# Second mixer: the recurrent branch and the forgetting attention, from two loops to one loop with a head of each

**Trace summary.** How to read it: one execution, slowest core, us unless ns; L and a number is a source line. 1 busy time by engine, 2 the same in 40 slices (tenths; PEclk the granted TensorE clock), 3 DMA queues, 4 the chain that set the end, 5 groups by cost and what they waited for, 6 DMA issues and landing times.

```text
span 3316.7 us, 32941 instructions
## 1 busy us (share of the span) xinstructions
PE 3100.7 (93%) x13526; PEld 2474.6 (75%) x13526; DVE 1099.7 (33%) x2055; ACT 1049.0 (32%) x1358; POOL 1258.9 (38%) x956
## 2 busy tenths in 40 slices
PE   7999988987999899998999879889999999989998
PEld 5888856864788688886888667776667877768886
DVE  6443054644322311005220267772221123142211
ACT  3222134224233322214222344443232234333221
POOL 2455422322037344443444322323233444344442
PEclk8999987988789999999999999999889999999999
DMA  6444211211014122221222211112122222212222
GB/s 255 189 184 174 102 64 44 77 39 39 8 64 140 64 102 89 102 96 70 94 97 102 76 61 64 51 52 76 51 76 77 91 102 88 89 64 102 96 95 76
DMA packets 42567, 296.76 MB, mean 89 GB/s; under 512 B 4657, under 2 KB 6961, under 8 KB 9522
## 3 DMA queue, kind: packets, MB, share of 16 engines
q1 hardware_dynamic: 37184, 263.47, 22.3%
q10 hardware_dynamic: 5234, 31.20, 2.4%
HBM read 292.55 MB, written 2.10 MB: 89 GB/s over the span
## 4 chain that ended last, share of the span: by engine, by line
PE 84%; DVE 7%; ACT 4%; issue 3%; DMA 1%; POOL 1%; ACTq 0%; SPq 0%; DVEq 0%
PE PS L208 21%; PE PS L209 21%; PE PS L210 21%; PE PS L1461 5%; PE PS L1487 1%; ACT WHI L181 1%; PE PS L1338 1%; PE PS L1309 1%; PE PS L1804 1%; DVE TR L355 1%; PE PS L1805 1%; PE PS L1173 1%; DMA RAW<-in_weights 1%; PE PS L452 1%; PE PS L230 1%
## 5 line engine op out<-in xcount | busy, mean ns | idle before, releaser
L194 POOL TENSOR_TENSOR WLO<-RAW,WHI 128x512 fp32r<-128x512 f32 x952 | 1258.7, 1354 | 2020.4 <-ACT WHI L181 2020.4
L208 PE MATMUL PS<-AHI,WHI 128*128 128x512 f32 x2088 | 834.8, 400 | 44.3 <-DVE ALO L364 18.5
L209 PE MATMUL PS<-ALO,WHI 128*128 128x512 f32 x2088 | 820.2, 393 | 0.0
L210 PE MATMUL PS<-AHI,WLO 128*128 128x512 f32 x2088 | 819.6, 393 | 0.0
L181 ACT ACTIVATE WHI<-RAW 128x2048 fp32r<-128x2048 f32 x238 | 454.8, 1911 | 526.9 <-DMA RAW<-in_weights 503.3
L208 PEld LDWEIGHTS PS<-AHI,WHI 128*128 128x128 f32 x2088 | 396.9, 190 | 140.5 <-issue 44.0
L209 PEld LDWEIGHTS PS<-ALO,WHI 128*128 128x128 f32 x2088 | 397.1, 190 | 87.1 <-issue 5.8
L210 PEld LDWEIGHTS PS<-AHI,WLO 128*128 128x128 f32 x2088 | 396.5, 190 | 84.1
L208 PE MATMUL PS<-HHI,WHI 128*128 128x512 f32 x704 | 274.0, 389 | 0.3 <-DVE MOD L460 0.3
L210 PE MATMUL PS<-HHI,WLO 128*128 128x512 f32 x704 | 273.9, 389 | 0.0
L209 PE MATMUL PS<-HLO,WHI 128*128 128x512 f32 x704 | 273.9, 389 | 0.0
(11 more groups left out here) (384 smaller groups left out, 3947.2 us busy)
## 6 DMA issues: line engine op xcount, KB each, us to landing
RAW<-in_weights SPq DMA_DIRECT2D x238, 1024.0 KB, 4.8
MW<-in_w_mod ACTq DMA_DIRECT2D x10, 2560.0 KB, 9.5
MWF<-in_w_mod SPq DMA_DIRECT2D x8, 1024.0 KB, 15.2
MW<-in_w_mod SPq DMA_DIRECT2D x1, 2560.0 KB, 29.2
X<-in_xT SPq DMA_DIRECT2D x1, 2048.0 KB, 14.2
out_xT<-X ACTq DMA_DIRECT2D x8, 256.0 KB, 2.0
MEMT<-in_memT ACTq DMA_DIRECT2D x1, 1024.0 KB, 5.2
MASKB<-in_consts ACTq DMA_DIRECT2D x1, 576.0 KB, 3.7
```

Of the source, the lines that this page charges most:

```text
L194: m = pool.tensor_tensor(WLO[:, n % SLOTS, cols], RAW[:, n % SLOTS, cols], WHI[:, n % SLOTS, cols].bitcast(F32), ALU.subtract)
L208: pe.matmul(out, WHI[:, slot, cols], hi, start=first, stop=False)
L209: pe.matmul(out, WHI[:, slot, cols], lo, start=False, stop=False)
L210: return pe.matmul(out, WLO[:, slot, cols], hi, start=False, stop=last)
```

**Old kernel.**

| what | us |
|---|---|
| median of 3 runs (3317.76 to 3326.62) | 3324.87 |
| the profiled execution | 3318.32 |
| its span | 3316.7 |
| PE busy | 3100.7 (93%) |
| POOL busy | 1258.9 (38%) |
| DVE busy | 1099.7 (33%) |
| ACT busy | 1049.0 (32%) |

**Reference program.**

```python
q_a, f_a, i_a, g_a, q_b, k_b, v_b, f_b, gates = jnp.split(h @ w_in[l], IN_OFFSETS, axis=-1)
o_a = rmsnorm(o_a.astype(x.dtype), hg_norm_g[l]) * jax.nn.silu(g_a)
y_a = o_a @ w_branch_a[l]
y_b = o_b.astype(x.dtype) @ w_branch_b[l]
y = (gate[:, :, 0] * y_a.astype(jnp.float32) + gate[:, :, 1] * y_b.astype(jnp.float32)).astype(x.dtype)
```

**Modification.** One loop over heads takes the place of the two. In iteration h each engine's list has the steps of recurrent head h and of attention head h, with the next heads' projections set between the pair products as whole groups of 24 matmuls. The pair products share one bank; `E` and `XC`/`SIG` have two buffers each; several tiles are reused in place (`SIG` holds queries and keys, `SIGG` the gate). ACT feeds four chunks per iteration. The f_b projection shares a chunk with the first head's v. The order of chunks follows. The norm of the recurrent output moves from the attention loop to the front of `gated_sum`, where the product with the recurrent branch waits for its pieces. `MEMSET`s of single columns are left out.

```diff
-    def gated_sum(m, rhs_a, rhs_b, SG, TZ, ZH, ZL, bias):
+    def gated_sum(m, rhs_a, rhs_b, SG, TZ, ZH, ZL, bias, first=None, ready_a=None):
...
                     linear(PS[:, f], slot, 0, P, A).then_inc(*g_mm.up(m, i, f))
+                    if first and i == 0 and f == 0:
+                        first[0]()
                     if i:
                         pe.wait_ge(*tz(m, i - 1, 1 - f))
-                    linear(PS[:, 3 - f], slot, D, P, rhs).then_inc(*u_mm.up(m, i, f))
+                    for q, x in enumerate(rhs):
+                        if ready_a and i == 0 and f == 1:
+                            pe.wait_ge(*ready_a(q))
+                        c = three(PS[:, 3 - f], slot, slice(D + q * P, D + (q + 1) * P), x, q == 0, q == len(rhs) - 1)
...
         def on_act():
+            if first:
+                first[1]()
             act.preload_act_table_set("sigmoid_and_others")
...
+            def pairs(h, o, left, right):
+                if o:
+                    pe.wait_ge(*e_mul(h, o))
+                    pe.wait_ge(*kept(h, o - 1))
...
+                    m = pe.matmul(PS[:, 2, cols], left[:, cols], right[:, cols], start=True, stop=True)
...
             n, slot = take()
-            linear(PS[:, 0], slot, 0, P, A).then_inc(*fb_mm.up())
+            for f in range(2):
+                linear(PS[:, 5 + f], slot, f * P, 2 * P, A).then_inc(*fqk_mm.up(0, f))
...
+            n, slot = take()
+            linear(PS[:, 3], slot, D, P, A).then_inc(*fb_mm.up())
+            linear(PS[:, 7], slot, 0, P, A).then_inc(*fv_mm.up(0))
...
+            turn_values(0)
...
+            for h in range(HG):
+                more = h < LAST
+                pairs(h, 0, SIG[h % 2][:, 1], SIG[h % 2][:, 0])
+                n, slot = take()
+                pe.wait_ge(*fqk_copy(h, 0))
+                linear(PS[:, 0], slot, 0, 2 * P, A).then_inc(*ig_mm.up(h, 0))
+                level(h, 1)
+                scores(h)
...
+                m.then_inc(*ks_turn.up(h))
+                linear(PS[:, 1], slot, P, 2 * P, A).then_inc(*ig_mm.up(h, 1))
+                level(h, 2)
...
+                m.then_inc(*i_turn.up(h))
+                if more:
+                    n, slot = take()
+                    linear(PS[:, 0], slot, 0, 2 * P, A).then_inc(*qf_mm.up(h + 1, 0))
+                level(h, 3)
...
+                m.then_inc(*st_mm.up(h))
+                if more:
+                    pe.wait_ge(*xg(h))
+                    linear(PS[:, 1], slot, P, 2 * P, A).then_inc(*qf_mm.up(h + 1, 1))
...
+                turn_weights(h)
+                level(h, 4)
+                if more:
+                    n, slot = take()
+                    pe.wait_ge(*f_pt(h, 2))
+                    linear(PS[:, 6], slot, 0, P, A).then_inc(*fv_mm.up(h + 1))
...
+                level(h, 5)
+                sum_values(h)
+                if more:
+                    n, slot = take()
+                    pe.wait_ge(*xc(h + 1))
+                    linear(PS[:, 0], slot, 0, 2 * P, A).then_inc(*fqk_mm.up(h + 1, 0))
+                level(h, 6)
+                if more:
+                    turn_values(h + 1)
+                    for q in range(DB // 2):
...
+                level(h, 7)
+                if more:
+                    for q in range(DB // 2, DB):
...
```

ACT's list of an iteration, with its four feeds (between the shown lines stand the exponentials for `KS`, `DEC` and `QS`, the copies of i, keys and turned v, and the square of the head before):

```diff
+            for h in range(HG):
+                level_exp(h, 1)
...
+                level_exp(h, 2)
+                feed()
...
+                level_exp(h, 3)
...
+                for i in ORDER:
...
+                level_exp(h, 4)
...
+                if h < LAST:
+                    feed()
+                level_exp(h, 5)
+                act.wait_ge(*xg(h))
+                sigmoid(("g", h), SIGG[:, :], XG[:, :])
+                for i in ORDER:
+                    act.wait_ge(*f_turn(h, bank_of(i)))
...
+                level_exp(h, 6)
+                if h < LAST:
+                    gates_of(h + 1)
+                    feed()
+                level_exp(h, 7)
+                if h < LAST:
+                    copy_v(h + 1)
+                    log_of(h + 1)
...
+                if h < LAST:
+                    feed()
+                    copy_qk(h + 1, 0)
+                    copy_turned_v(h + 1)
+                    copy_qk(h + 1, 1)
```

DVE's list, by levels. Behind level 0 stand `KS`, `QS` and the gated output of the head before, behind 1 the four masked minima, behind 2 `XG` and the four divisions, behind 3 the states, behind 4 the clip of the next head's q and f and the gate, behind 5 the keys of the next head and `PICKH`, behind 6 `OBL` and the running sum of the next head:

```diff
+            def level(h, o):
+                if o < 7:
+                    level_mul(h, o + 1)
+                keep(h, o)
+                if o < 6:
+                    level_sub(h, o + 2)
```

The norm at the gated sum, and the order of the chunks:

```diff
+        def norm_on_act():
+            act.wait_ge(*hg_sum())
...
+            for h in range(HG):
+                act.wait_ge(*to_gain(h))
+                act.activation(OAH[:, h], TO[:, h % 2], ACT.Copy).then_inc(*oa_hi.up(h))
...
     pair(q_a, f_a, 0)
-    chunk(blocks(np.pad(f_b, ((0, 0), (0, P - FOX)))))
+    pair(q_b, k_b, 0)
+    chunk(blocks(v_b[:, 0:P]), blocks(np.pad(f_b, ((0, 0), (0, P - FOX)))))
     for h in range(HG):
         pair(i_a, g_a, h)
         if h < HG - 1:
             pair(q_a, f_a, h + 1)
-    pair(q_b, k_b, 0)
-    for h in range(FOX):
-        chunk(blocks(v_b[:, h * P:(h + 1) * P]))
-        if h < FOX - 1:
+            chunk(blocks(v_b[:, (h + 1) * P:(h + 2) * P]))
             pair(q_b, k_b, h + 1)
```

More of the change, by code:

```diff
@@ L721, in on_dve @@
         def on_dve():
+            if first:
+                first[2]()
             for i in range(DB):
@@ L1477, in hgrn_on_pe @@
             n, slot = take()
-            linear(PS[:, 0], slot, 0, P, A).then_inc(*fb_mm.up())
-            freed[n] = fb_mm()
-            def pairs(h, o, left, right):
-                if o >= 2:
-                    pe.wait_ge(*kept(h, o - 2))
-                elif h:
-                    pe.wait_ge(*kept(h - 1, 6 + o))
-                for c in range(TT):
-                    m = pe.matmul(PS[:, 6 + o % 2, c * P:(c + 1) * P], left[:, c * P:(c + 1) * P],
-                                  right[:, c * P:(c + 1) * P], start=True, stop=True)
-                m.then_inc(*pair_mm.up(h, o))
@@ L1882, in fox_on_dve @@
[L1882 to L1896 removed]
+            dve.wait_ge(*fdec_act("ln"))
@@ new lines, in on_dve @@
+            dve.tensor_tensor(x_f, low_f, t_f, ALU.subtract).then_inc(*fdec.up("log"))
+            dve.wait_ge(*fdec("log"))
+            dve.memset(t_f, 1.0).then_inc(*fdec.up("one"))
+            dve.wait_ge(*fdec("one"))
+            dve.tensor_tensor_scan(low_f, t_f, x_f, 0.0, ALU.mult, ALU.add).then_inc(*fdec.up("sum"))
+            dve.wait_ge(*fdec("sum"))
+            dve.tensor_scalar(NEGC[0:FOX, :], low_f, -math.sqrt(P), None, ALU.mult).then_inc(*fdec.up("neg"))
+            dve.wait_ge(*bound_exp())
@@ new lines, in on_dve @@
+            dve.tensor_scalar(LB[:, :], LB[:, :], 1.0, None, ALU.add).then_inc(*bound.up("one"))
+            dve.wait_ge(*bound("one"))
+            dve.reciprocal(LB[:, :], LB[:, :]).then_inc(*bound.up("lb"))
+            dve.wait_ge(*bound("lb"))
+            dve.tensor_scalar(OML[:, :], LB[:, :], -1.0, 1.0, ALU.mult, ALU.add).then_inc(*bound.up("oml"))
+            dve.wait_ge(*bound("oml"))
+            dve.wait_ge(*fdec("neg"))
+            dve.wait_ge(*in_levels())
+            keys(0)
+            pick_head(0)
@@ new lines, in on_dve @@
+                if h:
+                    dve.wait_ge(*o_mm(h - 1))
+                dve.tensor_copy(STATE[:, 0], PS[:, 3, 0:P]).then_inc(*state.up(h, 0))
+                for c in range(1, TT - 1):
+                    dve.wait_ge(*state(h, c - 1))
+                    dve.scalar_tensor_tensor(out=STATE[:, c], in0=STATE[:, c - 1], scalar=DEC[:, c:c + 1],
+                                             in1=PS[:, 3, c * P:(c + 1) * P], op0=ALU.mult, op1=ALU.add) \
+                        .then_inc(*state.up(h, c))
@@ new lines, in on_dve @@
+                level(h, 4)
+                if h < LAST:
+                    clip(h + 1)
+                dve.wait_ge(*sig(("g", h)))
+                dve.tensor_tensor(SIGG[:, :], XG[:, :], SIGG[:, :], ALU.mult).then_inc(*gs.up(h))
+                level(h, 5)
+                if h < LAST:
+                    keys(h + 1)
+                    pick_head(h + 1)
+                level(h, 6)
+                dve.wait_ge(*fo_hi(h))
+                dve.tensor_tensor(OBL[:, h], PS[:, 5], OBH[:, h].bitcast(F32), ALU.subtract).then_inc(*fo_lo.up(h))
@@ new lines, in on_dve, with norm_on_pe @@
+                if h < LAST:
+                    scan(h + 1)
+                level(h, 7)
+                if h < LAST:
+                    level_sub(h + 1, 1)
+            weigh_out(LAST)
+        on_pe()
+        on_act()
+        on_dve()
+        OAH, OAL = at("OAH2", [P, DB, S], 64, F32R), at("OAL2", [P, DB, S], 80, F32R)
+        TO = at("TO", [P, 2, S], 110)
+        def norm_on_pe():
+            pe.wait_ge(*ssqo(LAST))
+            pe.matmul(PS[:, 7], ONES[:, :], SSQ[:, :], start=True, stop=True).then_inc(*hg_sum.up())
```

661 lines of the change are left out of this document (279 added, 382 removed).

**Forecast.** PE, 84% of the chain that ended last, was taken as the bound, with time saved only in its waits and slow clock. Gain 86.6 less 4 of waits and 20 of clock is 62.6: 3318.3 - 62.6 = 3256 us, range 3226 to 3295.

**Effect.** Faster: a run takes 2.7% less time than it did.

The kernel after takes 3232.04 us (median of four runs, 3229.88 to 3235.79), the kernel before beside it 3325.62. The ratio on record is 0.9731, 95% interval 0.9699 to 0.9763; the two medians alone give 0.9719. The forecast was 3256 in a range of 3226 to 3295, so the time lies in the range and 24 us under the forecast. It lies outside the favoured case's own range, 3245 to 3268; the case that came, the first rival's 3236, had been given 0.22. The profiled execution took 3233.09 us with a span of 3231.4, 85.3 less than before.

A forecast was written before the change was run, and what follows sets the result against it.

The forecast's parts named there:

- favoured case: Whole kernel: 3256 us with two to six clock falls in the scores, own range 3245 to 3268, chance 0.42.
- first rival: Scores: the clock never falls, so the kernel takes 3236 us; chance 0.22.
- PE's own work: One recurrent plus one attention head: 58.3 us at 2.4 GHz, unchanged; 11.3 us per pair of waits and slow clock winnable.
- The cover: Between pair products: projections or scores hide VectorE's 2.8 us of steps; 0.5 us of stalls left per iteration.
- The clock in the scores: Scores of the eight heads: four falls to the low clock at 5 us each, costing 20 us.
- The start: Start of the mixer: first pair product at about 1954, 5 us later than before, with 2 us of low clock behind.
- The last head: Last head without a following projection: five serial levels at some 3.9 us, first product at 2364, gated sum at 2406.
- The gated sum: Gated sum: PE waits 4.0 us for the third chunk, perhaps 1.7 of slow clock; 6.6 with the column sum.
- feed rival: Iteration's four feeds: each brings back a 2.6 us wait with 1.7 of slow clock, 17.4 per iteration; 3371 us, chance 0.07.
- the fall in all heads: Scores: the clock falls in all eight heads, so the kernel takes 3276 us; chance 0.13.
- VectorE as the bound: Loop: VectorE, slowed through POOL, pushes iterations to about 66 us instead of 61; 3296 us, chance 0.12.
- the feed that turns gain to loss: Iteration's feeds: returning waits make the kernel 53 us slower, 3371, with loss from the third such feed; chance 0.07.

The follow-up runs named there:

- e7b_pool_double: Kernel after, with each low part in the side by side loop computed twice on POOL, once into an unread scratch tile; 3235.98 us.
- e2_pause: Kernel after, with PICKH made only behind the copy of the head's second pair products, so TensorE stands still before the scores; 3285.34 us.
- e1_pick_early: Kernel before, with PICKH of the next attention head made right behind TO's gain of the present one; 3280.38 us.
- e6_old_two_fixes: Kernel before, with PICKH made early and one feed of the recurrent loop moved two levels later; ratio 0.9933 to the kernel before.
- e12_split_v: Kernel before with PICKH early, half the next values' projection set right ahead of the scores, and their turn between score blocks; 3278.74 us.
- e9_early_gate: Kernel after, with the gated sum's third-chunk feed early, first recurrent head's preparation earlier, and first gate projection spread over the last head's levels; 3227.94 us.
- e10_start: Kernel after with e9_early_gate's moves, plus VectorE's fills and mask copies earlier and one feed behind ScalarE's first pair exponential; 3214.07 us.
- e5_feed_first: Kernel after, with the feed of the gated sum's third weight chunk moved ahead of the recurrent branch's final norm on ScalarE; 3227.4 us.
- e3_scores_first: Kernel after, with the scores moved right behind the first pair products, ahead of a projection and the second pair products; 3241.44 us.
- e11_long_row: Kernel after, with output products, first pair products, scores, second pair products and turns in one row, both i projections behind; 3236.78 us.

**Why the prediction was right, and where it was not.**

**PE's own work, 58.3 us: right.** The first pair products of iterations 4 and 8 begin at 2131.08 and 2363.24, four iterations apart: 58.04 each. The terms hold one by one: from row to row of the fourth iteration, projections take 39.1 us, pair products 6.9, scores 5.8, transposes 2.1, weighted values 2.1, state and output 2.0. The gain of 11.3 us per pair came as reckoned, 11.6. Its split was off: the recurrent loop waited 30.6 / 8 = 3.8 us per head, not once 2.6.

**The cover: right, with more room than was given.** 0.5 us per iteration was set for stalls, 4 in all; PE had none in the seven iterations (408.37 of 408.37). VectorE was put at no more than 52 us busy, with 40 to 50 as a sign of being right, and is at 37.5, below both; the 17 us of delay beside POOL was a bound, and in that iteration only 23 of its 71 instructions meet POOL. e7b_pool_double shows that even 49.3 would do.

**The clock in the scores: the step that failed.** "I take four falls, 20 us, halfway between the ends"; measured were none, the first rival's case. The error is in the reading of the earlier trace rows, "So it isn't a pause alone that brings it down". The stretch 2351.4 to 2354.6 shows PE busy 3.20 of 3.20 us at 1.00, and was taken to say that the clock fell without a pause. But it begins 0.4 us behind the end of a pause of 1.42, and the fall follows at 2354.7; e2_pause shows the same order, standstill until 2162.72, fall at 2165.4. A stretch that begins behind the cause can't acquit it. The one head that kept its clock was also the one with no wait for PICKH ahead of its scores: seven waits stand in the list above for eight heads. So the rows spoke for the pause, though not without exception: that head had a wait of 1.8 us for FVF 1.3 us before its scores, and the first head of e2_pause kept its clock too.

With a pause ahead of the scores the clock fell in 14 of 16 heads (before and e2_pause). Without one it fell in four of twelve heads 1 to 6 of the old order (e1_pick_early and e6_old_two_fixes) and in none of six in e12_split_v; in the nine profiles of the side by side loop that have no pause, it fell neither in nor just behind the scores of any of heads 1 to 7. So the sentence on the pause is true of the old order, but the row that it was drawn from did not show it, and four falls did not follow from it: the pause was the main cause, and it was gone. Why the new order has none there at all, where the old one without the pause still has some, is not shown.

The Trainium skill (TensorE: Matmul & The Clock Gate, Why this matters for your kernels) says that throughput drops are avoided by leaving no long idle gaps between matmuls. The trace of the kernel after agrees, 408 us without a gap and without a fall; e1_pick_early, with falls at 2344 and 2395 and no wait ahead of them, does not agree in full, and the pauses that were followed by falls were short, 1.42 to 2.0 us. The prediction had that rule for its first rival, 3236, and weighed the misread row against it; 3233.09 was measured.

The scores of the kernel after, in the second stretch's form, answer to the earlier trace rows:

```profile
2138.40:2144.10 5.70, 5.70 (x18) 2.21 (x16) 4.46 (x9) 0.63 (x1) 3.30 (x3) 1.00 0.00 0
2254.50:2260.20 5.70, 5.70 (x17) 2.19 (x16) 3.59 (x9) 0.63 (x1) 3.73 (x3) 1.00 0.00 0
```

**The start: right.** 1954 was foreseen for the first product, it came at 1954.87 after a wait of 7.5 us, against 7.18 before. What was not asked is why it must wait. Most of it was order on VectorE: with the lower bound and the keys ahead of the forget gates' work, e9_early_gate has no wait for SIG. The 4.1 us that then came at the second pair products went in e10_start, with the fills and one feed moved.

**The last head: 4 us too long.** Its first product came at 2363.24 (2364 foreseen), the gated sum at 2402.33 (2406). Five levels in series were put at 3.9 us each. In PE's rows of that head, the fourth pair products, the sixth and the output, the five steps take 2400.75 - 2384.10 = 16.7, 3.3 each. They are not in series as reckoned: each wait of 0.4 us or more for a pair product there ends with the copy into PAIRS (keep), while the next level's E had been multiplied before that copy.

```profile
2384.10 1.13 PE L1495 MATMUL PS<-E 128*128 128x128 f32 x8 [0.47 <-DVE PAIRS L1811]
...
2391.55 1.13 PE L1495 MATMUL PS<-E 128*128 128x128 f32 x8 [1.78 <-DVE PAIRS L1811]
...
2400.75 0.71 PE L1627 MATMUL PS<-PAIRS,ITM 128*128 128x128 f32 x4 [0.81 <-DVE PAIRS L1811]
```

**The gated sum: right.** 4.0 us of wait and 1.7 of slow clock were foreseen for the third chunk; the wait was 5.4, the spell 3.4 us long, so 1.7. The reason was right too: e5_feed_first moved that feed alone, and both went.

**The sum.** Put in what was measured: no falls (20), no stalls (4), the last head 3.7 sooner, the gated sum's wait 1.4 longer, and 3256 becomes 3256 - 20 - 4 - 3.7 + 1.4 = 3229.7, against 3233.09 for the profiled execution; the other stages, which took 4.2 us more than before, cover the rest. Three of the four terms erred on the same side, and the time is in the range because the range reached down to the case without falls. (The feed rival's 17.4 per iteration should be 4 x 4.3 = 17.2, which changes nothing here.) Of the rivals, the fall in all heads, VectorE as the bound and the feed that turns gain to loss did not come; a feed in the wrong place can still cost time where there is no cover, as e6_old_two_fixes showed in the old loop; at the start of the new one e9_early_gate's rows point to it.

**What to carry to other kernels.**

When a stage alternates between a loop that leans on VectorE and one that leaves it free, running them side by side can gain the waits, and, where short standstills ahead of one-pass f32 products have been costing the fast clock as well, more than the waits. Try the small move first: taking one standstill out of the old order brought 39.8 of the 89.4 us. Before you call a fall of the clock unconditional, look at what the engine did in the microseconds ahead of the stretch, not only within it. And once the loop is tight, what is left sits at its edges: order the first and last iteration by hand, and keep POOL's work away from VectorE where nothing covers it.

**What the runs showed of the hardware.**

- How long a spell of low clock lasts went with what ran in it. The spell at the mixer's start lasted 10.2 us when a projection followed the first pair products (kernel after), and 23.9 us when the scores followed them (e3_scores_first, e11_long_row), though PE was busy for all of the 10 us from 1966 to 1976 at 0.50 (e3_scores_first).
- A standstill far shorter than the spell it brings can cost the fast clock: 1.42 us (kernel before) and 1.97 us (e2_pause) ahead of the scores were followed by 10.2 us at 0.50, and the fall came 3.7 and 2.7 us after the standstill had ended, with PE busy in between (1.2 to 3.7 us over all fourteen). A standstill is neither enough nor needed: in the recurrent loop of before, waits of 2.6 us that ended at 1967.1 and 2003.9 brought no fall, and e6_old_two_fixes fell twice for 10.2 us without one.
- VectorE's 256-wide subtraction took 1.48 to 1.50 us beside POOL and 0.41 without it (e9_early_gate). Doubling POOL's work, 23.4 to 46.5 us, added 11.8 us to VectorE's busy time per iteration, and nothing to the iteration (e7b_pool_double).
